# Attention with the probabilities as the stationary operand, in units of three and two key chunks

**Profiler page.** How to read it: one execution, slowest core, us unless ns; L and a number is a source line. 1 busy time by engine, 2 the same in 40 slices (tenths; PEclk the granted TensorE clock), 3 DMA queues, 4 the chain that set the end, 5 groups by cost and what they waited for, 6 DMA issues and landing times.

```text
span 2619.4 us, 38813 instructions; the slowest of 8 cores (2599.5 to 2619.4 us)
## 1 busy us (share of the span) xinstructions
PE 2356.3 (90%) x12919; PEld 1182.1 (45%) x13152; DVE 1126.7 (43%) x1676; ACT 1327.8 (51%) x1832; POOL 180.3 (7%) x258
## 2 busy tenths in 40 slices
PE   1669998899999999978699999999988899999997
PEld 0235544455555554544333333333344455555544
DVE  3332345552103531376455566666555621023213
ACT  1543336551114532446599999999945611123122
POOL 1000000000000000134400000000000000000000
PEclk9889999999999999989899999999999999999999
DMA  9442425574344752542322000001044743348522
GB/s 183 119 96 49 89 58 130 161 178 95 58 80 84 160 115 45 138 120 59 70 42 49 9 1 1 1 1 33 1 126 130 179 97 55 65 77 188 119 45 97
DMA packets 106397, 222.84 MB, mean 85 GB/s; under 512 B 15840, under 2 KB 40768, under 8 KB 105824
## 3 DMA queue, kind: packets, MB, share of 16 engines
q0 software_dynamic: 28640, 109.77, 24.3%
q1 hardware_dynamic: 77568, 110.58, 12.9%
HBM read 278.07 MB, written 43.06 MB: 123 GB/s over the span
## 4 chain that ended last, share of the span: by engine, by line
PE 78%; ACT 6%; DVE 6%; issue 5%; DMA 4%; SPq 1%; POOL 0%; ACTq 0%; DVEq 0%; POOLq 0%
PE psum L751 28%; PE psum L1071 10%; PE psum L1089 9%; PE psum L772 7%; PE psum L723 7%; PE psum L705 3%; DMA xblk<-x 3%; PE psum L653 2%; PE psum L808 2%; PE psum L823 2%; DVE ntmp L1900 2%; PE psum L1013 2%; PE psum L834 1%; ACT nsqB L1136 1%; ACT nsqA L1136 1%
## 5 line engine op out<-in xcount | busy, mean ns | idle before, releaser
L751 PE MATMUL psum<-HB,wgu 128*128 128x512 bf16 (+1 forms) x4144 | 769.4, 344 | 4.2
L1466 ACT ACTIVATE pT<-psum 128x1024 bf16<-128x1024 f32 (+1 forms) x608 | 561.6, 999 | 34.2 <-PE psum L1071 30.0
L751 PEld LDWEIGHTS psum<-HB,wgu 128*128 128x128 bf16 x4224 | 413.3, 98 | 348.8 <-issue 5.0
L1588 DVE TENSOR_TENSOR actb<-psum,tmpf 128x512 bf16<-128x512 f32 (+1 forms) x264 | 158.9, 602 | 678.6 <-PE psum L751 599.3
L1237 ACT ACTIVATE tmpf<-psum 128x512 f32<-128x512 f32 (+1 forms) x264 | 137.0, 522 | 411.2 <-PE psum L751 411.0
L1900 DVE RECIPROCAL ntmp<-psum 64x512 f32<-64x512 f32 x80 | 268.4, 3355 | 163.9 <-PE psum L1089 163.0
L723 PE MATMUL psum<-actb,wdb 128*128 128x512 bf16 (+1 forms) x1041 | 194.3, 343 | 0.8
L1071 PE MATMUL psum<-QG,KG 128*128 128x512 bf16 (+1 forms) x588 | 174.0, 374 | 20.9 <-ACT rpb L1400 16.2
L772 PE MATMUL psum<-actb,wdb 128*128 128x512 bf16 (+1 forms) x1040 | 189.9, 343 | 1.5 <-DVE actb L1588 0.7
L1071 PE MATMUL psum<-HB,KM 96*128 96x512 bf16 (+1 forms) x608 | 176.9, 372 | 3.9 <-issue 1.9
L1089 PE MATMUL psum<-pT,VG 128*128 128x512 bf16 (+1 forms) x601 | 176.1, 373 | 4.5 <-DVE QG L1911 4.1
(11 more groups left out here) (239 smaller groups left out, 2280.9 us busy)
## 6 DMA issues: line engine op xcount, KB each, us to landing
wgu<-wgu POOLq DMA_DIRECT2D x88, 512.0 KB, 6.1
x_scr<-xblk SPq DMA_DIRECT2D x12, 2048.0 KB, 8.4
xblk<-x_scr SPq DMA_DIRECT2D x12, 2048.0 KB, 11.6
wdb<-wdn POOLq DMA_DIRECT2D x32, 704.0 KB, 8.3
xblk<-x SPq DMA_DIRECT2D x8, 2048.0 KB, 11.6
awb<-ada_w POOLq DMA_DIRECT2D x16, 512.0 KB, 18.4
awby<-ada_w POOLq DMA_DIRECT2D x16, 512.0 KB, 5.1
y<-xblk SPq DMA_DIRECT2D x4, 2048.0 KB, 9.7
```

The source lines that it names most:

```text
L751: i = pe.matmul(ps[b][:, :n], wgu[s][:, kc, half * 128:(half + 1) * 128], HB[gi][:, kc, lt:lt + n], start=(kc == 0), stop=(kc == 7))
L1466: act.activation(pT[u % 4][:, :, :n], psum[:, b:b + 2, :n], AF.Exp, scale=0.125 if HEADS[j][0] == "g" else 96.0 ** -0.5).then_inc(*pe_x.in ...
L1588: dve.tensor_tensor(actb[:, hc, lt:lt + n], ps[ffn_bank(l, gi).of[("u", l, hc, gt)]][:, :n], tmpf[t_i % 4][:, :n], ALU.mult).then_inc(*hid ...
```

**Timings so far.**

| | before |
|---|---|
| median of 3 runs | 2619.87 us (2616.16 to 2939.74) |
| the profiled execution, its time | 2620.99 us |
| its span, slowest core (core 6) | 2619.4 us |
| granted TensorE clock, mean of core 6 | 0.974 |
| busy over the span: PE, ACT, DVE | 2356.3, 1327.8, 1126.7 us |
| attention stage, first scores to last value matmul | about 1302 to 1899 us |
| exponentials (L1466), 608 | 561.6 us |
| reciprocals (L1900), 80 | 268.4 us, 3355 ns each |
| idle of PE between the last value matmul and the output projection | 4.58 us, released by DVE |

**Computes.**

```python
def one_block(qblk):
    sc = jnp.einsum("bqhgd,bthd->bhgqt", qblk, k, preferred_element_type=jnp.float32) * scale
    p = jax.nn.softmax(sc, axis=-1).astype(v.dtype)
    return jnp.einsum("bhgqt,bthd->bqhgd", p, v)
...
return jnp.concatenate([oc, om], axis=-1) @ w_out
```

**Patch.** Stationary and moving operands of the value matmul change places: a block of 128 queries of `pT` is loaded, and 64 value columns and one column of ones move; queries then stand on partitions, and the sum in column 65. Units hold three and two chunks in turn (five PSUM banks instead of four; a unit may span two heads), values run three units behind. VectorE inverts 4 sums per partition and writes normalized pairs of heads; TensorE turns them (against an identity), and VectorE copies them to `cat1`.

```diff
+def _units():
+    units, now = [], []
+    for x in _pieces():
+        if now and (len(now) == 3 - len(units) % 2 or now[0][2][3] != x[2][3] or HEADS[now[0][0]][0] != HEADS[x[0]][0]):
+            units.append(now)
+            now = []
+        now.append(x)
+    return units + [now]
...
-    bs = Banks(range(4), book)
-    bv = Banks((4, 5, 6), book)
+    bs = Banks((0, 3), book)
+    bv = Banks((5, 6), book)
     bp = Banks((7,), book)
...
         def scores(u):
+            b = bs.ids[u % 2]
+            for k in range(b, b + len(UNITS[u])):
+                if k in book:
+                    pe.wait_ge(*book[k][0].at(book[k][1]))
+                book[k] = (pe_x, u)
...
+                m = pe.matmul(ps[b + i][:, :n], kt[:, kc * 128:(kc + 1) * 128], q, start=True, stop=True)
+            m.then_inc(*sm.inc(u))
...
         def values(u):
+            pe.wait_ge(*pe_x.at(u))
...
+                for t in range(n // 128):
+                    m = pe.matmul(ps[b][:, 65 * (c0 + t):65 * (c0 + t) + 65], pT[u % 4][:, i, 128 * t:128 * t + 128], vt,
+                                  start=(first and c0 + t == 0), stop=(last and c0 + t == 3))
+            m.then_inc(*pvm.inc(u))
+
+        def turn(j):
+            b = bp.take(("t", j), otw, j)
...
+            pe.wait_ge(*ctw.at(j))
+            for t in range(4):
+                m = pe.matmul(ps[b][:, 128 * t:128 * t + 128], osb[j // 2 % 2][:, t, :, :].rearrange("p g d -> p (g d)"), ident_b[:], start=True, stop=True)
+            m.then_inc(*otm.inc(j))
...
-        for u in range(len(UNITS) + 2):
+        for u in range(len(UNITS) + 5):
             if u < len(UNITS):
                 scores(u)
-            if u >= 2:
-                values(u - 2)
+            if 3 <= u < len(UNITS) + 3:
+                values(u - 3)
+            for j in done_at.get(u - 5, ()):
+                if HEADS[j][2] % 2:
+                    turn(j)
...
-            dve.reciprocal(ntmp[j % 2][o:o + 64, :], ps[bv.of[("O", j)]][lrow:lrow + 64, :]).then_inc(*rcp.inc(j))
+            o = ps[bv.of[("O", j)]][:, 0:260].rearrange("p (t d) -> p t d", t=4)
+            dve.reciprocal(ors[j % 2][:], o[:, :, 64:65]).then_inc(*rcp.inc(j))
```

More of the change, by code:

```diff
@@ L74 @@
 ADA_EARLY = 8
-ADA_UNITS = {10 + 12 * (ng - 8): ng for ng in range(8, 24)}
+ADA_UNITS = {10 + 10 * (ng - 8): ng for ng in range(8, 24)}
 def pairs_done(v):
@@ L110, with _pieces @@
 LATENT_LAST = [(who, i, b) for (who, i), b in LATENT_BANK.items()]
[L112 to L121, removed]
+def _pieces():
+    for j, (who, p, h, blk) in enumerate(HEADS):
+        if blk is None:
+            for i, b in enumerate(CTX_BLOCKS):
+                yield j, 18 + 2 * i, b, 2 * i, True, False
+                yield j, 19 + 2 * i, b, 2 * i, False, True
+        else:
+            for kc in range(18):
+                yield j, kc, blk, 0, kc == 0, kc == 17
+def _units():
[6 more added lines that the diff above has]
+    return units + [now]
+UNITS = _units()
+LAST_UNIT = {_x[0]: _n for _n, _u in enumerate(UNITS) for _x in _u}
+FIRST_UNIT = {_x[0]: _n for _n, _u in reversed(list(enumerate(UNITS))) for _x in _u}
+LAST_PAIR = {b[0]: j for j in range(71, 80, 2) for b in ([HEADS[j][3]] if HEADS[j][3] else CTX_BLOCKS)}
+done_at = {}
+for _j in range(len(HEADS)):
+    done_at[LAST_UNIT[_j]] = done_at.get(LAST_UNIT[_j], ()) + (_j,)
 PREP = {}
 for _p in range(4):
-    _first = FIRST_UNIT[40 + 10 * _p] - 72
+    _first = FIRST_UNIT[40 + 10 * _p] - 60
     for _i in range(12):
-        PREP[_first + 6 * _i] = (_p, _i)
+        PREP[_first + 5 * _i] = (_p, _i)
 COLS = {}
@@ L397, in build_pass @@
     oKG = [sb("oKG%d" % i, [128, 4, 1280], BF16, at=o + i * 10240) for i in range(2)]; o += 4 * NK * 2
-    VG = sb("VG", [128, 22, 192], BF16, at=o)
+    VG = sb("VG", [128, 22, 2, 66], BF16, at=o)
     wout1 = sb("wout1", [128, 8, D], BF16, at=o - 4 * NK * 2 + 20480); o += 22 * 192 * 2
@@ L418, in build_pass @@
     o = X0
-    VM = [sb("VM%d" % i, [128, 22, 192], BF16, at=o + i * 8448) for i in range(2)]; o += 2 * 8448
-    pT = [sb("pT%d" % i, [128, 2, 512], BF16, at=o + i * 2048) for i in range(4)]
+    VM = [sb("VM%d" % i, [128, 22, 2, 66], BF16, at=o + i * 8448) for i in range(2)]; o += 2 * 8448
+    pT = [sb("pT%d" % i, [128, 3, 512], BF16, at=o + i * 3072) for i in range(4)]
+    osb = [sb("osb%d" % i, [128, 4, 2, 64], BF16, at=NT0 + i * 1024) for i in range(2)]
+    ors = [sb("ors%d" % i, [128, 4, 1], F32, at=NT0 + 2048 + i * 64) for i in range(2)]
     o = X0
@@ L554, in build_pass @@
     ctw = sig("heads_written")
+    otm = sig("heads_turned")
+    otw = sig("pairs_written")
     prm = sig("latent_kv_projected")
@@ L696, in wout @@
                     pe.wait_ge(*yaw.at((3, 4 if v else 0)))
-                elif bi == 0:
-                    pe.wait_ge(*ctw.at(len(HEADS) - 1))
+                else:
+                    pe.wait_ge(*otw.at(LAST_PAIR[gt]))
                 side.push(norm(job_no[((l, 0), gt)], NORM_AT[gt]), 0)
@@ L1051, in scores @@
         def scores(u):
[L1052 to L1069, removed]
@@ L1070, in scores @@
-            for i in range(2):
-                m = pe.matmul(ps[b + i][:, :n], kt[:, (kc + i) * 128:(kc + i + 1) * 128], q, start=True, stop=True)
+            b = bs.ids[u % 2]
[3 more added lines that the diff above has]
+                book[k] = (pe_x, u)
+            for i, (j, kc, (gt, grp, lt, n, v), c0, first, last) in enumerate(UNITS[u]):
+                who, p, h, _ = HEADS[j]
+                if who == "g":
+                    if p == 0 and h == 0 and first:
+                        pe.wait_ge(*qd.at(("qn", gt, 3) if v else ("QG", gt, 3)))
+                    if u == 0 and i == 0:
+                        pe.wait_ge(*kdup.at("all"))
+                    kt, q = KG[:, h // 4 * 2 + h % 2, :], QG[grp][:, p, lt:lt + n]
+                else:
+                    if first and h % 2 == 0 and j % 10 == 0:
+                        pe.wait_ge(*prd.at((p, 11)))
+                    if p == 0 and h == 0 and first:
+                        pe.wait_ge(*qrow.at(gt))
+                        pe.wait_ge(*qac.at(("qn", gt, 3)))
+                    kt, q = KM[p % 2 * 2 + h % 2][:, :], QM[grp][0:96, h, lt:lt + n]
+                m = pe.matmul(ps[b + i][:, :n], kt[:, kc * 128:(kc + 1) * 128], q, start=True, stop=True)
@@ L1072, in scores @@
             m.then_inc(*sm.inc(u))
         def values(u):
[L1075 to L1082, removed]
-            pe.wait_ge(*pe_x.at(u))
@@ L1084, in values @@
[L1084 to L1090, removed]
-            m.then_inc(*pvm.inc(u))
+            pe.wait_ge(*pe_x.at(u))
+            for i, (j, kc, (gt, grp, lt, n, v), c0, first, last) in enumerate(UNITS[u]):
+                who, p, h, blk = HEADS[j]
+                if first and c0 == 0:
+                    bv.take(("O", j), ctw, j)
+                    for x in bv.free:
+                        pe.wait_ge(*x[0].at(x[1]))
+                b = bv.of[("O", j)]
+                vt = VG[:, kc, h // 4, 0:65] if who == "g" else VM[p % 2][:, kc, h % 2, 0:65]
+                for t in range(n // 128):
+                    m = pe.matmul(ps[b][:, 65 * (c0 + t):65 * (c0 + t) + 65], pT[u % 4][:, i, 128 * t:128 * t + 128], vt,
+                                  start=(first and c0 + t == 0), stop=(last and c0 + t == 3))
@@ L1093, in latent_kv @@
+            m.then_inc(*pvm.inc(u))
+        def turn(j):
+            b = bp.take(("t", j), otw, j)
+            for x in bp.free:
+                pe.wait_ge(*x[0].at(x[1]))
+            pe.wait_ge(*ctw.at(j))
+            for t in range(4):
+                m = pe.matmul(ps[b][:, 128 * t:128 * t + 128], osb[j // 2 % 2][:, t, :, :].rearrange("p g d -> p (g d)"), ident_b[:], start=True, stop=True)
+            m.then_inc(*otm.inc(j))
         def latent_kv(p, step):
@@ L1460, in act_prog @@
         act.wait_ge(*o_st.at("all"))
-        for u, (j, kc, (gt, grp, lt, n, v), first, last) in enumerate(UNITS):
+        for u, x in enumerate(UNITS):
+            n = x[0][2][3]
             if u >= 4:
@@ L1464, in act_prog @@
             act.wait_ge(*sm.at(u))
[L1465 to L1468, removed]
+            b = bs.ids[u % 2]
+            act.activation(pT[u % 4][:, 0:len(x), :n], psum[:, b:b + len(x), :n], AF.Exp,
+                           scale=0.125 if HEADS[x[0][0]][0] == "g" else 96.0 ** -0.5).then_inc(*pe_x.inc(u))
         wout(1, None)
@@ L1471, in act_prog @@
         side.drain()
-    done_at = {LAST_UNIT[j]: (j,) for j in range(len(HEADS))}
     def dve_prog(dve):
@@ L1797, in dve_prog @@
             for g in range(2):
-                dve.tensor_copy(VG[:, k0 // 128:k0 // 128 + nv, 128 * g:128 * g + 64], pv[:, :, g, :]).then_inc(*kd.inc(("v", gt)))
+                dve.tensor_copy(VG[:, k0 // 128:k0 // 128 + nv, g, 0:64], pv[:, :, g, :]).then_inc(*kd.inc(("v", gt)))
             dve.wait_ge(*ka.at(("krs", gt)))
@@ L1892, in invert @@
         def invert(j):
-            who, p, h, blk = HEADS[j]
```

(36 more changed lines are left out.)

**Effect.** Slower: a run takes 2.6% more time than it did.

The changed kernel is slower: the ratio to the kernel before is 1.0262, 95% interval 1.0239 to 1.0286. It took 2684.0, 2687.3 and 2689.15 us against 2616.16, 2618.3 and 2619.87 us before; the profiled execution is that of 2687.3 us. The prediction was 2625 us, with a range of 2575 to 2668.

What follows compares the result with a forecast made beforehand. The prediction took the three-bank score-buffer loop to bind at 2.49 us per five chunks: 38 us more, less 18, 3 and 2 regained, plus 3 for turns, sum +18, less partly hidden lags: 2625 us, range 2575 to 2668.

Steps and rivals of the forecast that it cites:

- the values' matmuls get cheap: Attention stage, TensorE: per chunk one 512-column matmul becomes four of 65 columns, 0.7 to 1.1 us per five chunks beside 1.07 for scores.
- The forecast slow side, every load exposed: Attention value matmuls: each exposes its whole 0.096 us load; TensorE needs 3.6 us per five chunks, kernel about 2900 us.
- an exponential over three banks takes 1.446 us: Attention stage, ScalarE: 512 columns more cost 0.425 us; a unit of three takes 1.355, both units 2.285 against 2.325 before.
- The rival that ScalarE's own 2.285 us set the pace: Attention stage: the loop doesn't bind, ScalarE does; 9 + 18 + 5 less 3 us gained, about 2590 us; chance one in three.
- The loop of the three-bank buffer binds: Attention score buffers: three banks freed together make a loop of 2.49 us per five chunks, 0.165 x 230 = 38 us more.
- 18 of the 27.7 us of ScalarE's waits behind inserted work come back: Attention stage: perhaps 18 us of ScalarE's 27.7 us waiting for scores return, mostly behind inserted projections.
- the turns and the bank that they share: Attention stage: turning the normalized pairs and the PSUM bank shared for it were to cost some 3 us.
- 3 us at the end of the stage: Before the output projection: 3 of the 4.6 us of waiting were to come back.
- A lower granted clock: Whole kernel: a less busy TensorE gets a lower granted clock than the 1.00 before; chance one in twelve.
- lags that partly hide: Attention stage: the summed +18 us was reduced where lags partly hide, giving 2625 to 2635 us.
- the longer round: Attention stage: the longer loop of three banks freed together costs 0.165 us per five chunks, times 230, 38 us more.

**Why the prediction was wrong.**

The main cause of the slowdown is a longer round of the score buffers, in two parts. A unit's banks come free only when its exponential has ended, then the scores run, then the next exponential. With three banks freed together a round of five chunks takes 2.50 us where 2.5 units of two took 2.325. And TensorE waited for the one exponential that frees them three times, once for each bank, which stretched the round to 2.715 us. With the doubled waits alone taken out, the kernel took 2638 us and not 2687: 49 of the 69 us over the 2618 before. With units of two chunks as well, 2609 us, under the kernel before. Neither TensorE's small matmuls nor ScalarE's work sets the pace of the changed kernel.

- *TensorE: the values' matmuls get cheap, 0.7 to 1.1 us for the twenty of five chunks, and TensorE no longer binds.* Right, and their price was just under the low end: twelve took 0.53 us, the last one 0.193 long, so one each 0.031 us with its own stationary tile, and 20 x 0.031 = 0.62 us. With 5 x 0.213 for the scores that is 1.7 us of a round of 2.7. The Trainium skill ("TensorE: Matmul & The Clock Gate", "Back-to-back issue gap") gives about 81 ns as the sustained spacing of load and matmul pairs at 128 columns, and about 56 ns for the gap of its formula without the load. The trace disagrees with the first and agrees with the second: 0.057 us at 128 columns, each matmul with its own load. The forecast slow side, every load exposed, did not come.
- *ScalarE: an exponential over three banks takes 1.446 us, and the next can start 1.355 us after it.* Right: 1.451 us, and 2.37 - 1.02 = 1.35. The rival that ScalarE's own 2.285 us set the pace did not come: with the doubled waits out the round was 2.50.
- *The loop of the three-bank buffer binds, at 2.49 us: the exponential 1.446, 0.14 until the scores that reuse its banks start, the scores 0.80, 0.10 to the next exponential.* Right in kind, and right in number once the doubled waits are out (2.50). The failed step is one term of this sum, the 0.14 us. It was taken over from the kernel before, where one wait stands ahead of the scores. In the changed code each bank brings a wait, three of them, and the term measured 0.35 us. (0.35 - 0.14) x 230 rounds = 48 us. The code that shows this was in the diff: `scores` no longer takes its banks by the helper that drops equal waits, but by a loop that waits for each bank.
- *18 of the 27.7 us of ScalarE's waits behind inserted work come back.* Wrong: with the doubled waits out, 23.4 us were still there between 1310 and 1960 us, so some 4 came back. The prediction booked the turns and the bank that they share at 3 us. In fact inserted projections stood behind a turned pair until VectorE had copied it out. With units of two these waits were 22.1 us, and with a bank of its own for the turning as well 6.7 us, and the kernel took 2587 us, 0.988 of the kernel before.
- *3 us at the end of the stage.* Right: 4.6 us of waiting before the output projection became 1.0 us before the last turn and 0.2 behind it.
- *A lower granted clock.* Did not happen: 0.974 for the slowest core's mean in both kernels.

The sum of the prediction was 18 us over the kernel before, 2637; the forecast of 2625 took 12 off for lags that partly hide, and no run shows these. The kernel with the doubled waits out took 2638 us. That it came so near to the sum is partly luck, as two errors met: 14 us of ScalarE's waits did not come back, and going from units of two to units of three and two cost 29 us (2638 less 2609) where the longer round was put at 38; where these 9 go stays open. The doubled waits are the 49 us from there to 2687.

**What to carry to other kernels.**

When two engines hand buffers to and fro, write down the round (produce, signal, consume, signal) for every buffer and compare it with the work; a larger batch in the same number of buffers lengthens the round by all that it adds, and saves only a fixed part. Count the waits as instructions in that round: a wait for something already known to be true still costs, so waits on one signal are merged to the strictest. A busy engine in the chain of waits is not proof that it binds. Add one small delay to the round and see whether the time grows by it; and look in the trace for places where the other engine is ahead, as there the busy one shows its own pace (0.86 us a unit here, against the 0.93 of the round).

**What the runs showed of the hardware that was not expected.**

A wait that is already met costs 0.10 to 0.11 us on TensorE when it stands directly ahead of a matmul that everything else waits for, twice the 51 ns of its record: 0.21 us for two (0.35 against 0.14), 0.10 us a round with units of two (1.96 against 1.86), and the same in the kernel before. In whole kernels this was 49, 29.5 and some 21 us (0.79% of 2619, interval 0.31 to 1.26%). Where TensorE is behind and the exponentials are ahead, the same doubled wait cost nothing: 0.86 us a unit with it and without.

The record of a load of a stationary tile is 97 to 98 ns long, and yet pairs of a load and a 65-column matmul followed each other every 0.031 us: the length of the record is not what a load costs in such a stream.
